# A hybrid decoder step on one core: odd projection interleaved with its prompt attention, fused norms, packed samples, moved copies

### Which function is being tuned?

```python
def odd_mixer(x, w_in, w_out, past):
    proj = jnp.einsum('btd,de->bte', x, w_in).reshape(B, T, N_DIL, 3, DIL_HEADS, HEAD_DIM)
    for g in range(N_DIL):                      # windows 128, 512, 2048; dilations 1, 4, 16
        q, k, v = proj[:, :, g, 0], proj[:, :, g, 1], proj[:, :, g, 2]
        if past is None:                        # prompt
            o, lse = dilated_prompt_attention(q, k, v, win, dil, slopes)
            new.append(jnp.stack([k[:, T - keep:], v[:, T - keep:]], axis=2))
        else:                                   # samples, against the cache
            ...
            new.append(jnp.stack([k_all[:, T:], v_all[:, T:]], axis=2))
    wts = jax.nn.softmax(jnp.stack(lses, 0), axis=0)
    o = jnp.einsum('gbth,gbthd->bthd', wts, jnp.stack(outs, 0))
    return jnp.einsum('bte,ed->btd', o.reshape(B, T, ODD_MIX), w_out), new

def post_norm(x, f, g, b):
    z = DEEPNORM_ALPHA * x + f
    zc = z - jnp.mean(z, -1, keepdims=True)
    var = jnp.mean(zc * zc, -1, keepdims=True)
    return zc * lax.rsqrt(var + LN_EPS) * g + b
```

### What was edited?

**Odd stage.** The input weights are laid out by head pair. `OD_ITEMS` lists the new order: the six q and k tiles of head pair 0, then v, then the q and k tiles of pairs 1 to 3, with the k transposes of a pair strewn in between. v is now computed with tokens on partitions: 8 items of 384 columns for the two prompt blocks, and one item with the 32 samples in four column groups. Items alternate between two PSUM banks. From the first tile of pair 1 on, `PAUSES` puts the steps of the prompt attention behind certain items: at a pause TensorE scores unit n+1, transposes the weights of unit n and multiplies unit n-1 with v. Units now go head pair by head pair; each query block of a pair gets its own transposed output. Eleven pauses (0 to 10) lie between tiles, three follow the last k transposes, two end the stage. Distances, sums and outputs of the attention live in `gb`, so that gain and bias of norm 2 are loaded later.

**Norms.** Two fused VectorE passes (subtract mean and multiply by gain into PSUM; multiply by the reciprocal root and add the bias) take the place of the separate ones; GpSimd has none. ScalarE makes both halves of the turn to `xT`, and loads the tables of root and sigmoid early by a small instruction.

**Samples.** Both output projections compute the 32 sample rows in four column groups of 256, in PSUM bank 4; ScalarE unpacks them. The even projection frees both weight slots at its end.

**Copies.** Group 3 goes in two halves, after the even output weights and after the odd weights 0 to 3; the small ones after v; group 2 after the last cache block.

```diff
-            for hf, m in enumerate((3, 4)):
-                w = wait_slot(pe, 0, m)
-                for t in range(3):
-                    rows = ROWS[t]
+            w = [wait_slot(pe, 0, 3), wait_slot(pe, 0, 4)]
+            for t in range(2):
+                for hf in range(2):
                     for j in range(8):
-                        ins = pe.matmul(ps[0:rows, 2 * t + hf, :], mixT[:, j, t * P:t * P + rows],
-                                        w[:, j * BANK:(j + 1) * BANK], start=j == 0, stop=j == 7)
-                    if hf:
-                        ins.then_inc(s_f, 1)
-                    elif t == 2:
-                        ins.then_inc(s_mid, 1)
-                if hf:
-                    pe.wait_ge(s_f, 3)
-                else:
-                    pe.wait_ge(s_mid, 1)
+                        ins = pe.matmul(ps[:, 2 * t + hf, :], mixT[:, j, t * P:(t + 1) * P],
+                                        w[hf][:, j * BANK:(j + 1) * BANK], start=j == 0, stop=j == 7)
+                ins.then_inc(s_f, 1)
+            for j in range(8):
+                for d in range(4):
+                    at = j * BANK + 256 * (d % 2)
+                    ins = pe.matmul(ps[32 * d:32 * d + 32, ACC_SAMPLES, 0:256], mixT[:, j, 2 * P:NT],
+                                    w[d // 2][:, at:at + 256], start=j == 0, stop=j == 7)
+            ins.then_inc(s_f, 1)
...
         def ln_act(act, turn):
+            act.activation(col(0, ROOT), col(0, EPS_COL), ACT.Sqrt)
...
+            def turned(t):
+                if turn < 3:
+                    for hf in range(2):
+                        xt_copy(act, lambda dst, src: act.activation(dst, src, ACT.Copy), turn + 1, hf, (t,))
...
             root(0)
             if turn % 2:
-                samples_act(act, turn // 2)
-            root(1)
-            norm(0)
-            root(2)
-            norm(1)
-            norm(2)
-
+                samples_act(act, turn)
+                root(1)
+                turned(0)
+                root(2)
+                turned(1)
+            else:
+                root(1)
+                samples_act(act, turn)
+                turned(0)
+                turned(1)
+                root(2)
+            turned(2)
...
-        def ln_pool(pool, turn):
...
+            def gain(t):
+                v.wait_ge(s_gb, 32 * (turn + 1))
+                done(v.scalar_tensor_tensor(out=centred(t), in0=x_tok[0:ROWS[t], t, :], scalar=col(t, MINUS_MEAN),
+                                            in1=gb[0:ROWS[t], 0, :], op0=ALU.add, op1=ALU.mult), False)
...
+            def bias(t):
+                done(v.scalar_tensor_tensor(out=x_tok[0:ROWS[t], t, :], in0=centred(t), scalar=col(t, RSTD),
+                                            in1=gb[0:ROWS[t], 1, :], op0=ALU.mult, op1=ALU.add), False)
...
+            if turn % 2:
+                statistics(1)
+                root(0)
+                bias(0)
+                gain(1)
+                statistics(2)
+                root(1)
+                bias(1)
+            else:
+                root(0)
+                bias(0)
+                statistics(1)
+                gain(1)
+                root(1)
+                bias(1)
+                statistics(2)
             gain(2)
+            root(2)
+            bias(2)
...
+            act.activation(col(0, OFFSET), col(0, EPS_COL), ACT.Sigmoid)
...
+        OD_ITEMS = []
+        for i in range(4):
+            turns = [("k", i - 1, n) for n in range(3)] if i > 1 else []
+            for n in range(6):
+                OD_ITEMS.append(("qk", i, n))
+                if turns and n % 2 == 0:
+                    OD_ITEMS.append(turns.pop(0))
+            if i == 0:
+                for n in range(8):
+                    OD_ITEMS.append(("v", n, 0))
+                    if n % 3 == 0:
+                        OD_ITEMS.append(("k", 0, n // 3))
+                OD_ITEMS.append(("v", 8, 0))
+        OD_ITEMS += [("k", 3, n) for n in range(3)]
+        at_item = {x: n for n, x in enumerate(OD_ITEMS)}
+        LAST_QK = at_item["qk", 3, 5]
+
+        PROMPT_START = at_item["qk", 1, 0]
+        PAUSES = {at_item["qk", i, k]: 4 * (i - 1) + n for i in range(1, 4) for n, k in enumerate((1, 3, 5) if i == 1 else (2, 3, 5))}
+        PAUSES.update({at_item["qk", i, 0]: 4 * (i - 1) - 1 for i in (2, 3)})
+        PAUSES.update({at_item["k", 3, n]: 11 + n for n in range(3)})
...
+            def pause(n):
+                if n < 15:
+                    scores(n + 1)
+                weights_t(n)
+                if n:
+                    values(n - 1)
+                if n % 2 and n > 2:
+                    turn(n // 2 - 1)
...
+            for n, (kind, a_, b_) in enumerate(OD_ITEMS):
+                if n >= 2:
+                    item_copied(pe, n - 2)
+                bank = 2 + n % 2
...
+                elif kind == "v" and a_ < 8:
+                    quarter, t = divmod(a_, 2)
+                    w = wait_slot(pe, 1, 1 + quarter // 2).rearrange("p (c n) -> p c n", c=NC)
+                    for c in range(NC):
+                        ins = pe.matmul(ps[:, bank, 0:384], xT[:, c, t * P:(t + 1) * P],
+                                        w[:, c, 384 * (quarter % 2):384 * (quarter % 2) + 384], start=c == 0,
+                                        stop=c == NC - 1)
+                elif kind == "v":
+                    for c in range(NC):
+                        for d in range(4):
+                            w = ring[:, slot_of(1 + d // 2), :].rearrange("p (c n) -> p c n", c=NC)
+                            ins = pe.matmul(ps[32 * d:32 * d + 32, bank, 0:384], xT[:, c, 2 * P:NT],
+                                            w[:, c, 384 * (d % 2):384 * (d % 2) + 384], start=c == 0, stop=c == NC - 1)
...
+                if n == PROMPT_START:
+                    scores(0)
+                if n in PAUSES:
+                    pause(PAUSES[n])
+            pause(14)
+            pause(15)
+            values(15)
+            turn(7)
+            items_copied(pe, len(OD_ITEMS) - 1)
...
+        def od_samples_pe(pe):
+            for j in range(4):
+                w = w_out[j] if j < 3 else ring[:, slot_of(14), 0:D]
+                for d in range(4):
+                    ins = pe.matmul(ps[32 * d:32 * d + 32, ACC_SAMPLES, 0:256], mixT[:, j, 2 * P:NT],
+                                    w[:, 256 * d:256 * d + 256], start=j == 0, stop=j == 3)
...
+            sp.wait_ge(s_ln, LN_ALL * 2)
+            sp.dma_start(gbf[:, 0:9 * P], a["c_prompt"]).then_inc(s_dp, 16)
...
+            gain_bias(2, a["ln1_g"][1], a["ln1_b"][1])
...
-            pool.wait_ge(s_ring[0][slot_of(2)], loaded(0, 2))
-            shift(o[names[3][0]], a[names[3][1]], names[3][2])
+            pool.wait_ge(s_ring[0][slot_of(4)], loaded(0, 4))
+            shift(o[names[3][0]], a[names[3][1]], names[3][2], range(4))
...
+            pool.wait_ge(s_ring[1][slot_of(3)], loaded(1, 3))
+            shift(o[names[3][0]], a[names[3][1]], names[3][2], range(4, NB))
...
+                    for dst, src, w in names[:2]:
+                        shift(o[dst], a[src], w)
...
+            pool.wait_ge(s_ring[1][slot_of(9)], loaded(1, 9))
+            shift(o[names[2][0]], a[names[2][1]], names[2][2])
```

416 lines of the change are left out of this document (242 added, 174 removed).

### What does the profiler show before the change?

The page is one execution under the profiler, slowest core; times in us unless marked ns, Lnnn a source line. Parts: engine busy times, 40 slices in busy tenths (PEclk is TensorE's granted clock), DMA queues, the critical chain, the costliest instruction groups (busy, mean ns, idle before and its releaser), DMA issues.

```text
span 1823.4 us, 28976 instructions
## 1 busy us (share of the span) xinstructions
PE 1682.1 (92%) x11230; PEld 934.7 (51%) x11294; DVE 499.5 (27%) x1329; ACT 446.3 (24%) x834; POOL 272.4 (15%) x661
## 2 busy tenths in 40 slices
PE   7887889999999999979998978979999999999994
PEld 5663444444444454436776866544444444444441
DVE  4340432222221222231012333361222222222224
ACT  1430512222222222240001222251222222222223
POOL 1000421111111111100300000042111111111101
PEclk9958899999999999988998559989999999999998
DMA  9999259999999999945695526446999999999970
GB/s 307 327 321 312 106 201 386 354 372 361 354 372 361 368 365 354 371 165 218 207 336 187 208 81 229 186 192 273 371 368 355 373 361 354 371 361 358 370 318 26
DMA packets 113857, 540.78 MB, mean 297 GB/s; under 512 B 18821, under 2 KB 22661, under 8 KB 79636
## 3 DMA queue, kind: packets, MB, share of 16 engines
q1 hardware_dynamic: 110864, 481.67, 68.7%
q0 software_dynamic: 2880, 58.41, 9.6%
q10 hardware_dynamic: 68, 0.08, 0.0%
HBM read 535.69 MB, written 59.58 MB: 326 GB/s over the span
## 4 chain that ended last, share of the span: by engine, by line
PE 79%; DVE 4%; ACT 2%; issue 2%; POOL 0%; DMA 0%; DVEq 0%; SPq 0%
PE ps L1263 24%; PE ps L1283 13%; PE ps L1238 11%; PE ps L1293 9%; PE ps L1510 8%; PE ps L666 2%; PE ps L1588 2%; PE ps L1300 2%; PE ps L687 1%; PE ps L1670 1%; PE ps L675 1%; PE ps L1248 1%; PE ps L1603 1%; PE ps L1271 1%; DVE x_tok L373 1%
## 5 line engine op out<-in xcount | busy, mean ns | idle before, releaser
L1263 PE MATMUL ps<-ring,arena 128*64 128x512 f32 x2048 | 450.4, 592 | 1.6 <-ACT arena L1350 1.6
L1263 PEld LDWEIGHTS ps<-ring,arena 128*64 128x64 f32 x2048 | 148.2, 137 | 291.7 <-issue 290.0
L1283 PE MATMUL ps<-ring,arena 128*64 128x512 f32 x1024 | 233.9, 598 | 0.9 <-ACT arena L1355 0.9
L1238 PE MATMUL ps<-arena 128*128 128x128 bf16 (+1 forms) x3584 | 223.4, 219 | 1.9 <-POOL arena L1226 1.1
L1238 PEld LDWEIGHTS ps<-arena 128*128 128x128 bf16 (+1 forms) x3584 | 207.3, 98 | 18.6 <-issue 16.0
L1293 PE MATMUL ps<-arena 128*128 128x512 bf16 x704 | 164.3, 382 | 15.6 <-issue 9.9
L1350 ACT ACTIVATE arena<-ps 128x512 f32<-128x512 f32 x128 | 76.4, 597 | 358.4 <-PE ps L1238 358.4
L1226 POOL TENSOR_SCALAR arena<-arena 128x64 bf16<-128x64 f32 x384 | 160.3, 443 | 14.0 <-POOLq L1223 14.0
L1510 PE MATMUL ps<-xT,ring 128*128 128x288 f32 x576 | 143.5, 411 | 1.3 <-PE ps L1510 0.9
L1218 POOL COPY arena<-misc 128x64 f32 x64 | 15.3, 239 | 845.6 <-POOLq L1215 845.6
L1293 PEld LDWEIGHTS ps<-arena 128*128 128x128 bf16 x768 | 70.3, 98 | 134.4 <-issue 52.2
(11 more groups left out here) (290 smaller groups left out, 1416.8 us busy)
## 6 DMA issues: line engine op xcount, KB each, us to landing
ring<-in_w_exp_gate SPq DMA_DIRECT2D x128, 1024.0 KB, 7.8
ring<-in_w_exp_up SPq DMA_DIRECT2D x128, 1024.0 KB, 10.1
ring<-in_w_exp_down SPq DMA_DIRECT2D x128, 1024.0 KB, 7.2
out_dil_kv_sample<-in_cache_dil_kv POOLq DMA_DIRECT2D x8, 4080.0 KB, 61.7
ring<-in_w_in_odd SPq DMA_DIRECT2D x6, 3072.0 KB, 15.0
out_dil_kv_sample<-in_cache_dil_kv POOLq DMA_DIRECT2D x8, 2032.0 KB, 39.6
ring<-in_cache_dil_kv SPq DMA_DIRECT2D x4, 2048.0 KB, 18.0
ring<-in_cache_dil_kv SPq DMA_DIRECT2D x32, 256.0 KB, 7.0
```

The source lines that it names most:

```text
L1238: ins = pe.matmul(ps[:, TOK_A + hf, (c % 4) * P:(c % 4 + 1) * P], lhs, pm[0:m, q, k // 3, :], start=k == 0, stop=k == 6)
L1263: ins = pe.matmul(ps[64 * u:64 * u + CAP, WORK, :], MO["xg"][:, c, u * CAP:(u + 1) * CAP], w[:, c], start=c == 0, stop=c == NC - 1)
L1283: ins = pe.matmul(ps[64 * u:64 * u + CAP, TOK_A + hf, :], MO["hT"][:, j, 64 * u:64 * u + CAP], w[:, j, hf * BANK:(hf + 1) * BANK], start=j ...
```

### How fast was the old version?

| | us |
|---|---|
| runs, median of 3 (lowest, highest) | 1825.02 (1824.02, 1827.88) |
| the profiled execution | 1825.56, span 1823.4 |
| even output projection, first to last product | 150.4 to 194.9 |
| router product of expert stage 0 starts | 208.1 |
| expert loop 0 | 248.4 to 808.9 |
| odd projection | 826.9 to 985.9 |
| odd prompt attention | 986.8 to 1074.6 |
| odd decode and output projection | 1083.3 to 1189.2 |
| router product of expert stage 1 starts | 1202.4 |
| expert loop 1 | 1243.4 to 1802.3 |
| end | 1823.4 |

### What was predicted before the run?

TensorE was taken as the bound, busy 92% of the span, with losses outside the MoE loops in clock, a weight wait, sample rows and norms. Gains of 74.8 us from 1825.56 gave 1750.8, predicted as 1750.5 us, range 1734 to 1786.

### What happened to the run time?

New time over old: 0.9707, so faster.

The changed kernel takes 1772.56 us (median of four runs, 1772.05 to 1773.89), against 1826.42 (1824.02 to 1827.88) for the kernel before: a ratio of 0.9707, 95% interval 0.9691 to 0.9724. It is 54 us faster, where 75 were forecast. The range of 1734 to 1786 holds it; the forecast's own 1740 to 1763 does not. The profiled execution has a span of 1770.8 us, 52.6 less than before.

The account below looks back on a forecast made before the run.

Parts of the forecast that it names:

- Decode: Decode stage: products unchanged, and the late group-2 copies beside SyncE's loads taken to cost 0 us (0 to 20 lost).
- rival (b): Decode: copies starve the loads; TensorE waits 13 us for a cache block, later loads add some 7; 1771 us, chance 0.10.
- Odd stage: Odd projection and prompt attention: from 247.6 to 208 us, attention at full clock; gain 39.6 us (25 to 46).
- the waits of the stage: Odd stage: 6 us (0 to 12) taken for all waits, with two PSUM banks instead of four.
- the tail's clock: Five attention units after the last projection tile: 6 us taken for low clock; wholly low 13.5, wholly full 0.
- Rival (a): Odd stage: the clock swings in the interleaved stretch; with half the pauses falling, 24 us lost; 1774 us, chance 0.17.
- Even output projection: Even output projection: the wait for its weights goes, 8.4 us (8 to 9), and packed samples save 9.9 us.
- Norm 0: After the even projection: gain 0.1 us (0 to 4), the norm's gain eaten by router weights queued behind expert 1's.
- Norm 1: Norm before the odd stage: one VectorE chain of three blocks, no GpSimd adds; gain 6.4 us (3 to 8).
- Norm 2: After the decode: packed samples save 5.0 us, the norm some 2, but routing awaits router weights; gain 2.9 (2 to 5).
- Norm 3: Last norm: a VectorE chain of 12.6 us; gain 4.9 us (3 to 6).
- Sigmoid table: Routing in both layers: the 1.28 us table load moves under the router product; gain 2.6 us (1 to 3).

Follow-up runs that it names:

- e1: The changed kernel with all eight group-2 copies issued early, right behind those of group 1, instead of behind the last cache block; 1744.09 us.
- small-packet kernel: The changed kernel with each late group-2 copy cut into two transfers of alternate pieces of 4,064 bytes; 1774.06 us.
- e4: The changed kernel with all 16 attention units behind the last projection item, none between the tiles; 1784.99 us.
- e10: e7 with unit 1's half of the pipeline moved behind the three k items, for less idle time at the joint; 1753.35 us.
- e7: The changed kernel with two attention units between the last tiles and fourteen behind the last item; 1750.39 us once, 1779.44, 1782.84 and 1782.95 in three runs.
- e9: The kernel before, with only the group-3 copies issued later, when the second half of w_out_even is in the ring; 1816.46 us against 1825.95.
- e3: The changed kernel with the router weights issued ahead of expert 1's weights in both layers; 1763.32 us.
- e8: The changed kernel without the early sigmoid table load, and with GpSimd waiting for the last norm's VectorE work before its closing waits; 1774.38 us.
- e5: The changed kernel with four of the eight group-2 copies issued early, behind those of group 1, and four left late; 1744.35 us.
- e11: The changed kernel with eight attention units between the tiles and eight behind the last item; 1759.33 us.

### Why was the prediction right and wrong?

**Decode, forecast 0 of loss, measured 29.** This is the step that failed. I had read in the earlier trace rows that loads get nearly nothing beside the copies, and then took 0 all the same, because "the loads for the second group of sequences are wanted only from 45 us into the decode". That was a misreading. What the earlier trace rows show 45 us into the decode, at 1128.78, is the second round of that group's transposes. The first stands behind the last scores of the first group, 28.9 us into the decode:

```profile
1112.20 1.07 PE L1588 MATMUL ps<-square,ring 128*128 128x128 f32 x8
```

In `e1`, too, it is 29.0 us. In the changed kernel TensorE came to it at 39.7, held up by the first wait, and stood for 15.04 us; even at 45, at 1057.5, it would have had to wait for the 1067.29. The first block came late as well, 26 us after its issue, as rival (b) had it. And 3 MB of table, gain, bias and output weights were queued ahead of the second group's loads, and all of it stood behind 16.6 MB of copies. Against `e1` the decode is 30.2 us longer: TensorE waited 23.9 us, and the rest went in products at low clock, some 5 us of it right behind the two waits (0.50 from 1038.4 to 1041.3 and from 1067.3 to 1071.2). Rival (b), 1771 with a chance of 0.10, is what happened, with its first wait 4 us too long and its second part 8 too short. I gave it little weight since one block was only 512 KB. I should have summed what SyncE wants from the engines in the 50 us ahead of the last wanted block, and the copies with it: 16.6 MB at 310 GB/s were in the text, 53 us from 996.6.

The page "DMA: Bandwidth & Descriptors" of the Trainium skill, section "Queues, rings and completion order", says that a transfer engine takes turns between queues, a packet from each. The trace agrees: from 1030 to 1050 the copies had 141 packets and the loads 152, in the small-packet kernel 704 and 700. I had drawn the wrong conclusion from it. One packet each means equal time only if the packets are equal, and here they were 45 KB (5.46 MB in 120, from 1012 to 1030) and 4 KB. By that rule this term was never 0.

**Odd stage, forecast 39.6, measured 47.4.** The sum by parts held: 16 instructions of 384 columns take 5.40 us alone and 15.75 for three items, 42.3 in all against 42.6; the samples of v 5.37 against 6.4; the waits of the stage add up to 5 us against 6. The term that was off is the tail's clock, "I take 6": it was 0. Rival (a), swings of the clock between the tiles, did not happen once; that the median is near its 1774 is chance, for it came about in another way. By the rule that the page "TensorE: Matmul & The Clock Gate" of the Trainium skill gives under "A second HAM failure mode: psum-queue depth-cycling" this kernel should have paid for its two banks and short stops; the trace disagrees, 1.00 from 880 to 1003.

**My reason for the clock was half wrong.** I had written that narrow products "do not lift the clock", from the earlier trace rows. For the attention that stands: in the kernel before, TensorE is busy 37.95 of 38 us at 0.50, in `e4` 76.93 of 78. It is no rule for all narrow products: at the start of the decode the transposes, 128 columns wide, and the scores have the clock back at 1.00 within 5 us (before: 0.50 from 1083.3 to 1086, 1.00 from 1088 to 1092). And I went on as if they could not hold it either, and as if the tiles between them were what holds it. `e10` shows 45 us of them at 1.00. What interleaving does, as far as `e10` and `e7` show it, is to keep TensorE from idling while the first units go through VectorE and ScalarE. With two units between the tiles and the idle stretch avoided, the stage is within 5.7 us of the one with eleven.

**Even output projection**, 18.3 forecast, 18.7 measured, and `e9` gives its first half alone.

**Norm 0**, 0.1 forecast, -1.8 measured. The mechanism was right (the router weights behind expert 1's 4.2 MB), `e3` shows its price as 6.4 us, and the transfer took 2 us longer than my sum.

**Norm 1** 6.4 against 5.9. **Norm 2** with the packed samples: 5.1 us from the samples against 5.0, and 2.6 lost to the router weights against 2.1.

**Norm 3**, 4.9 forecast, 7.8 measured. VectorE's chain, 1755.83 to 1768.40, is the 12.6 us of the forecast:

```profile
1755.83 0.69 DVE L365 SCALAR_TENSOR_TENSOR x_tok<-x_tok,ps 128x512 f32<-128x512 f32 x1 [1.85 <-PE ps L1309]
...
1767.13 1.27 DVE L379 SCALAR_TENSOR_TENSOR x_tok<-ps,stats,gb 32x1024 f32<-32x1024 f32 x1
1768.42 0.34 SPq L2178 DMA_DIRECT2D out_y_sample<-x_tok  x1
```

The other 2.9 are GpSimd's end, which no longer follows the last norm (`e8`). I had not looked at what lies between the last store and the end of the span.

**Sigmoid table**, 2.6 forecast, 0 measured (`e8`). I took an idle stretch of VectorE behind a table load for a cost of that load. What released the logits' transposes was TensorE's own order, a shared-expert product group of 2.21 us that covers the load.

### What carries over to other kernels?

A bulk copy costs what its place costs: before moving one, write down which loads are issued until it is through, when their last is wanted, and whether copies and loads together fit in that time. Here a queue with large packets starved one with small packets, and smaller packets only moved the wait. Where TensorE goes from wide to narrow work, look at the idle time at the joint first: where it was about 2 us, the narrow work behind it took 29 to 35 us longer in all but one run, and in the order that avoided it none of five runs lost them.

### What was not expected of the hardware?

- Narrow products (64 to 256 columns, float32) held the granted clock at 1.00 for some 45 us in `e10`, and those of the attention never lifted it from 0.50, neither in the kernel before (1000 to 1080, TensorE busy 73.59 of 80 us) nor in `e4` from 965 to 1043 (76.93 of 78). In the decode the clock rose within 5 us of 128-column transposes, and in `e5` it fell to 0.52 with no idle time before it, behind 2.87 us of 32-column products.
- One program had two times, 1750.4 and some 1781 us (`e7`), 2.01 us of idle time ahead of narrow work; with 0.60 and 0.47 in its place five of five runs were at 1753. Behind 1.2 us of idle time the clock fell in `e11` and stayed in `e10` and in the changed kernel.
- Two queues with work moved about equal numbers of packets, whatever their size: 141 to 152 and 704 to 700, less evenly 120 to 89 and 607 to 495 from 1012 to 1030. Also in the kernel before, while its group-3 copies ran, from 60 to 141 us:

```profile
q0 software_dynamic: 487, 25.52, 94.3%
q1 hardware_dynamic: 489, 0.97, 5.0%
```

- The span ends 2.4 us behind the last store's issue, or 5.2 (the kernel before) and 6.2 (`e8`) when GpSimd has worked on or waited for the last norm.
